# The recurrence joined to the mix stage, with the Fourier scaling and one layout moved on VectorE

**Profiler page.** One profiled execution on the slowest core, in us unless ns is written; L12 is line 12 of the kernel. 1 busy time (PEld: TensorE's weight loads), 2 busy tenths in 40 slices (PEclk: granted clock), 3 DMA queues, 4 the chain that ended last, 5 costly groups with the idle time before them and its releaser, 6 DMA issues.

```text
span 2006.8 us, 33615 instructions
## 1 busy us (share of the span) xinstructions
PE 1891.1 (94%) x13862; PEld 1003.6 (50%) x13862; DVE 764.0 (38%) x1546; ACT 476.8 (24%) x982; POOL 243.3 (12%) x295
## 2 busy tenths in 40 slices
PE   6999999999999999999899959988898999999997
PEld 2455775444444444434355438888733444444443
DVE  3551441111111100022332347766432888988001
ACT  3022552200000000033211544444322222221001
POOL 1150111000000000012000035465200000000000
PEclk9999799999999999999899979999999999999999
DMA  5421001233432223333311200000021222222222
GB/s 206 168 74 66 30 1 63 97 133 126 147 128 82 84 95 126 105 115 137 118 53 53 69 1 5 5 4 4 15 78 63 74 73 81 75 73 73 84 84 94
DMA packets 43861, 158.63 MB, mean 79 GB/s; under 512 B 5016, under 2 KB 5672, under 8 KB 42712
## 3 DMA queue, kind: packets, MB, share of 16 engines
q1 hardware_dynamic: 37440, 133.19, 19.7%
q10 hardware_dynamic: 6296, 23.58, 3.2%
HBM read 152.01 MB, written 6.31 MB: 79 GB/s over the span
## 4 chain that ended last, share of the span: by engine, by line
PE 88%; DVE 5%; ACT 5%; issue 1%; POOL 1%; DMA 0%; ACTq 0%; DVEq 0%; POOLq 0%
PE psum L330 46%; PE psum L1202 21%; PE psum L1990 2%; PE psum L1994 2%; PE psum L995 2%; PE psum L976 1%; PE psum L589 1%; PE psum L1152 1%; DVE mem L2149 1%; PE psum L963 1%; PE psum L1750 1%; PE psum L632 1%; PE psum L1342 1%; PE psum L2001 1%; DVE mem L2177 1%
## 5 line engine op out<-in xcount | busy, mean ns | idle before, releaser
L330 PE MATMUL psum<-mem 128*128 128x512 f32 (+1 forms) x2272 | 963.0, 582 | 30.3 <-DVE mem L483 15.3
L330 PEld LDWEIGHTS psum<-mem 128*128 128x128 f32 x2272 | 427.4, 190 | 536.4 <-issue 521.3
L1202 PE MATMUL psum<-mem 128*128 128x512 f32 x960 | 421.1, 598 | 4.1 <-DVE mem L2463 2.6
L1202 PEld LDWEIGHTS psum<-mem 128*128 128x128 f32 x960 | 181.7, 191 | 235.7 <-issue 228.0
L2544 DVE SCALAR_TENSOR_TENSOR mem<-mem 128x512 f32<-128x512 f32 x352 | 235.1, 746 | 0.0
L386 POOL TENSOR_TENSOR mem<-mem 128x512 f32<-128x512 f32 x24 | 30.4, 1267 | 1082.4 <-ACT mem L370 1082.0
L1990 PE MATMUL psum<-mem 64*64 64x64 f32 x1920 | 74.5, 222 | 11.7 <-DVE mem L2177 4.4
L1295 ACT ACTIVATE mem<-mem 128x512 f32<-128x512 f32 x22 | 13.9, 630 | 290.7 <-DVE mem L1311 290.7
L1231 DVE SCALAR_TENSOR_TENSOR mem<-psum,mem 128x512 f32 x16 | 12.0, 751 | 179.1 <-PE psum L1202 179.1
L1994 PE MATMUL psum<-mem 64*64 64x64 f32 x1920 | 71.2, 221 | 2.6 <-issue 2.4
L1990 PEld LDWEIGHTS psum<-mem 64*64 64x64 f32 x1920 | 65.0, 136 | 17.3 <-DVE mem L2177 10.0
(11 more groups left out here) (341 smaller groups left out, 1758.8 us busy)
## 6 DMA issues: line engine op xcount, KB each, us to landing
mem<-in_units SPq DMA_DIRECT2D x248, 512.0 KB, 3.4
mem<-in_cw ACTq DMA_DIRECT2D x2, 2048.0 KB, 10.3
mem<-in_wn ACTq DMA_DIRECT2D x1, 2048.0 KB, 8.7
bias_tiles<-bias_scratch ACTq DMA_DIRECT2D x1, 2048.0 KB
mem<-bias_tiles ACTq DMA_DIRECT2D x1, 2048.0 KB, 10.3
mem<-in_xT ACTq DMA_DIRECT2D x1, 2048.0 KB, 9.6
x_scratch<-mem ACTq DMA_DIRECT2D x1, 2048.0 KB, 8.7
mem<-x_scratch ACTq DMA_DIRECT2D x1, 2048.0 KB, 7.8
```

What stands on the lines that cost most here:

```text
L330: last = pe.matmul(dst, ring[:, slot, k, :], rhs(k), start=(k == 0), stop=(k == 7))
L1202: last = eng.matmul(ps[m % 4], ring[:, slot, k - 8 * part, :], rhs(k), start=(k == 0), stop=(k == ktiles - 1))
```

**Timings so far.**

| what | before |
|---|---|
| median of three runs | 2006.48 us |
| the profiled execution | 2008.59 us, span 2006.8 us |
| TensorE matmul busy | 1891.1 us (94%) |
| VectorE / ScalarE / GpSimd busy | 764.0 / 476.8 / 243.3 us |
| granted TensorE clock, mean | 0.976 |
| clock at 1137 to 1173, 1173 to 1182, 1182 to 1195 us | 1.00, 0.78, 0.50 |
| clock at 1195 to 1214, 1214 to 1232 us | 0.91, 1.00 |
| TensorE matmul busy in 1173 to 1195 us | 2.56 us |
| DMA in 1173 to 1195 us | at most 1% of the engines |

**Computes.**

```python
def fourier_mix(u, g):
    b, t, _ = u.shape
    uf = u.astype(jnp.float32).reshape(b, t, FOURIER_GROUPS, FOURIER_W // FOURIER_GROUPS)
    y = jnp.fft.fft2(uf, axes=(1, 3), norm="ortho").real
    return rms_norm_2(y.reshape(b, t, FOURIER_W), g).astype(u.dtype)
...
def rwkv_scan(prep, state0, readout):
    ...
    def step(s, inp):
        r_t, k_t, v_t, kk_t, a_t, w_t = inp
        sa = jnp.einsum("dbhij,dbhj->dbhi", s, kk_t)
        s = (s * w_t[..., None, :] - sa[..., :, None] * (kk_t * a_t)[..., None, :]
             + v_t[..., :, None] * k_t[..., None, :])
        y = jnp.einsum("dbhij,dbhj->dbhi", s, r_t) if readout else None
        return s, y

    return lax.scan(step, state0, xs)
...
    out = jnp.concatenate([fourier_mix(u[..., :FOURIER_W], f_g).astype(h.dtype), rw_l], axis=-1) @ w_out
```

**Modification.** The recurrence becomes a part joined to `mix`, so the barrier between the two is gone. In its place VectorE waits for the last low-rank read and for the Fourier sum, GpSimd for the last use of the rates, and TensorE for the root of the Fourier norm. VectorE's scaling of the four Fourier tiles moves from the end of `mix` to a place behind the first mask of the recurrence. The layout of the first iteration's second direction moves from GpSimd (`lay(1, 0)`) to VectorE (`lay_first`).

```diff
@@ mix, dve
                 for hp in range(4):
                     rates(hp)
-                eng.wait_ge(rooted, 1)
-                for ct in range(4):
-                    eng.scalar_tensor_tensor(fT[:, ct, :], fT[:, ct, :], col("fo_g", ct), rstd, ALU.mult, ALU.mult)
@@
-        @stage
+        @joined
         def rwkv():
@@ rwkv, pe
+                eng.wait_ge(sem("fo_rooted"), 1)
                 raw_beta(0)
@@ rwkv, dve
+                def lay_first():
+
+                    s, q, c = st_[1], e[1], chunk(1, 0)
+                    eng.wait_ge(q["exps"], 1)
+                    eng.tensor_tensor(sig[1][:, c], sig[1][:, c], kkC[:, c], ALU.mult)
+                    eng.tensor_tensor(kka[1][:, c], kka[1][:, c], s["e2"], ALU.mult)
+                    eng.tensor_tensor(kd[1][:, c], kd[1][:, c], s["e2"], ALU.mult).then_inc(q["laid"], 1)
@@
                 arrived(eng, "rwkv")
+                eng.wait_ge(sem("lr_read"), 8)
+                eng.wait_ge(sem("fo_summed"), 1)
                 for d in range(2):
                     scan(d, 0)
                 for d in range(2):
                     eng.memset(st_[d]["M"], 0.0).then_inc(both["moved"], 1)
                 scan(0, 1)
                 scan(1, 1)
+                lay_first()
                 mask_beta(0)
+                eng.wait_ge(sem("fo_rooted"), 1)
+                for ct in range(4):
+                    eng.scalar_tensor_tensor(fT[:, ct, :], fT[:, ct, :], col("fo_g", ct), rstd, ALU.mult, ALU.mult)
                 for d in range(2):
                     begin(d, 0)
@@ rwkv, pool
                 for d in range(2):
                     prev(d, 0)
-                for d in range(2):
-                    lay(d, 0)
+                eng.wait_ge(sem("lr_used"), 8)
+                lay(0, 0)
                 for d in range(2):
                     prev(d, 1)
```

**Predicted.** The prediction took one dependency chain across engines, not throughput, as the bound. Earlier scans, exponentials and layout bring the last begin 6.5 us sooner, later iterations only shifting: 2000.0 us, with 8 chances in 10 for 1994 to 2006.

**Effect.** Change in run time: -0.36%.

The changed kernel takes 1999.54 us, the median of nine runs (1997.21 to 2003.66), against 2007.21 us for nine runs of the kernel before (2000.28 to 2009.38). The ratio is 0.9964, with a 95% interval of 0.9951 to 0.9977: faster by 0.36%, 7.7 us. The profiled execution took 2000.82 us, with a span of 1999.0 us.

What follows compares the result with a forecast made beforehand.

Steps and rivals of the forecast that it cites:

- The limit at ScalarE: At the recurrence's exponentials: behind Ln and Exp in ScalarE's order, they start at about 1179.05 us, not 1183.88, 4.8 us earlier.
- The layout moved to VectorE: Second direction's layout, 1.9 us on GpSimd, runs beside the first's; both laid at about 1182.9 us instead of 1189.67.
- The scaling "mostly under the 3.0 us" of GpSimd: Ahead of begin on VectorE: Fourier scaling from 1184.6 to 1187.4 us, mostly hidden under GpSimd's two first inverses, 3.0 us.
- some slowing: GpSimd beside a busy VectorE: slowing allowed for, without a figure, in placing the last begin near 1188.2 us.
- The later iterations "should only shift": Recurrence after its first iteration: later iterations depend on the same chain and should only shift; no separate size given.
- The sum of 6.5 us: At the end of the joint: the last begin comes near 1188.2 us instead of 1194.76, 6.5 us gained.
- The way in which it could have been slower: At the joint: GpSimd and VectorE stretch each other, TensorE's clock returns later, about 2018 us; slower by over 0.5%: 0.05.

**Why the prediction was right, and which step in it was off.**

**The outcome, and its main cause.** The forecast was 2000.0 us, no more than 0.5% from the time before; measured were 1999.54 us and a ratio of 0.9964 (0.9951 to 0.9977), and 0.9979 (0.9966 to 0.9992) when the same kernel was timed again. The main cause is that the scans, and with them the exponentials, no longer wait for the Fourier norm and its scaling: the first scan starts 0.1 us after the last sigmoid of the gates instead of 6.92 us, and the recurrence's last preparatory step on VectorE (the begin) comes at 15.2 us instead of 19.7, the same in two traces of each kernel. That is 4.5 us, 0.22% of the time, won at the joint, the stretch from that sigmoid to that begin. It is the only part of the difference that is shown to come from the change.

**The barrier was no cause by itself: right in kind.** The forecast put the gain on the order of the work and gave the barrier no price of its own. With the barrier alone removed, and the scaling still ahead of the scans, the last begin came at 19.40 us, 0.29 us sooner than before. With the scaling moved and the layout split but the barrier put back it came at 17.56 us, 2.1 us sooner. Without the barrier it came at 15.2. Each wait hides behind the other: the scaling hid what the barrier cost, and removing the barrier paid 2.4 us only once the scaling was out of the way.

**The limit at ScalarE: right.** The scans could start 6.9 us earlier, but the forecast counted only 4.8 us, as the exponentials stand behind Ln and Exp, the root of the Fourier norm, in ScalarE's order. They started 3.86 us after the last sigmoid, against 8.81 before: 4.95 us. Both sets then ran back to back, at 3.86 and 4.57 us.

**The layout moved to VectorE: mis-sized.** The layout of the second direction was to run beside the first direction's, with both directions laid 7.8 us after the last sigmoid and the masks done at 9.5. Measured were 8.8 and 10.5. VectorE could have begun it at 5.4 us, when the exponentials ended, and began at 6.4, since the second iteration's two scans stand ahead of it in VectorE's order. They took 1.76 us together, where the first iteration's two took 1.27, and the forecast left them out. The layout itself ran for 2.45 us from its first start to its last end; begun at 5.4 it would have ended at 7.8, as forecast (an estimate), so the wait behind the scans is what was missing. VectorE's three operations took 0.80, 0.86 and 0.95 us beside GpSimd's layout of the first direction, 2.6 us in all, and GpSimd's own third operation and the one behind it were drawn out as well (0.82 and 0.91 us, where the same operations take 0.64 and 0.72 us alone). With this layout back on GpSimd the last begin came at 15.99 us: the move is worth 0.8 us.

**The scaling "mostly under the 3.0 us" of GpSimd: the step that failed.** The scaling was to run on VectorE for 2.75 us while GpSimd took 3.0 us for the two first inverses, and the last begin was to come 13.1 us after the last sigmoid, 6.5 us sooner than before. It took 4.15 us, and the inverses' four operations took 1.17, 1.05, 1.18 and 1.05 us instead of 0.73 each. With the scaling moved to the end of the recurrence these operations took 0.72 to 0.73 us again and the last begin came at 13.65 us, so the overlap costs 1.56 us. The forecast had allowed for "some slowing" without a figure; its sum leaves 0.5 us for it (9.5 us and the 3.06 us from the first inverse to the last begin make 12.6, not 13.1). The miss of 2.1 us adds up from these: 1.0 us at the layout and 1.6 at the scaling, less the 0.5 allowed for. The Trainium skill, page "SBUF — State Buffer", section "Who interferes with whom", says that a VectorE instruction with two inputs in SBUF contends with a GpSimd instruction that reads SBUF, and the scaling and the inverse are such a pair. This case agrees that they contend. The same page of the Trainium skill, section "SBUF: two separate sides", also has the loser of the shared ports block fully for the whole instruction. Here both sides were stretched by some 45 to 60% at once, and the eight operations took 4.7 us together where 2.74 and 2.9 us one after the other would make 5.6, so the measurement shows less than a full block.

**The later iterations "should only shift": true on the average, not in one trace.** At the first begin of the second iteration the changed kernel was 4.04 us ahead in the first pair of traces and 4.15 in the second (30.80 against 34.84 us, and 30.78 against 34.93). The rows of the first pair, before and after:

```profile
1209.91 0.45 DVE L2167 STREAM_TRANSPOSE mem<-mem 128x256 f32<-128x256 f32 x1 [0.24 <-PE psum L1990]
...
1204.80 0.45 DVE L2173 STREAM_TRANSPOSE mem<-mem 128x256 f32<-128x256 f32 x1 [0.25 <-PE psum L1987]
```

Behind it the traces scatter. From the last sigmoid to the last scan of the recurrence two traces of the kernel before took 207.57 and 210.34 us, and two of the changed one 203.43 and 206.59. The means differ by 3.9 us, and to the last copy of the recurrence by 3.1 us (273.19 and 275.30 us before, 269.41 and 272.85 after), the size of the 4.5 us of the joint or a little less, but one program differs from itself by 2 to 3 us.

**The total was near in part by luck.** The sum of 6.5 us was 2 us too high at the joint. The measured 7.7 us hold about 3 us more than the joint. In the profiled pair, 7.8 us apart, 3.78 us of the joint's gain stood at the end of the recurrence, 1.07 us lay ahead of any changed instruction, and 3.0 us lay in two pauses behind the recurrence, where TensorE ran at half clock, 0.50 of full, for less of the time (the mean matmuls 5.33 against 6.67 us, the first stretch of the output projection 49.30 against 50.99). The first of the two is at least partly chance: a second trace of the kernel before took 5.80 us for it. The half clock there lasted 6.8 us in both of these traces but began 0.8 us ahead of the matmuls in one and 2.5 us in the other; in both traces of the changed kernel it lasted 3.4 us. The second stayed: 49.30 us in both traces of the changed kernel, 50.74 to 50.99 us in the six others, among them two kernels that differ from the changed one by a single move on other engines (the scaling to the end of the recurrence, the second layout back to GpSimd). Whether the change sets these two lengths, or the traces happened to agree, stays open. The second timing of the changed kernel, 0.21% faster than before, is about what the joint alone would give.

**The timed ratios don't tell the parts apart.** With the barrier removed alone, with the barrier back, and with the second layout back the last begin came 0.29, 2.13 and 3.70 us sooner than before, and the kernels were faster by 0.15, 0.16 and 0.13% (3.0, 3.2 and 2.6 us). For the barrier alone that is 2.7 us more than the joint shows, with an interval of 0.2 to 6 us for the 3.0. So the shares above are read from the stretch between two events and not from the whole time.

**The way in which it could have been slower** did not come. It was that VectorE and GpSimd stretch each other and TensorE's clock stays down for longer, at 2018 us; no sum stood behind that figure. The first half came true and cost 1.6 us at the scaling, within a gain that it did not eat. The clock did the opposite, as the windows show (start and end us, length, busy us of the five engines, granted clock, DMA share, GB/s). In the kernel before, it came back to full in this window:

```profile
1197.00:1199.00 2.00, 1.82 (x38) 1.55 (x34) 1.65 (x5) 0.00 (x0) 1.48 (x3) 0.61 0.00 0
```

and in the changed one in this:

```profile
1193.00:1195.00 2.00, 2.00 (x48) 2.00 (x48) 1.78 (x4) 0.64 (x2) 0.69 (x1) 0.66 0.00 0
```

The recurrence's first level of matmuls on TensorE started 18.70 us after the last sigmoid before and 15.01 us after it now, and the return of the clock moved along with it, by about 3 us. In windows of half a us the clock was at 0.50 for 20.5 us around the joint in both traces of the kernel before, and for 17.1 us in both of the changed one.

**What to carry to other kernels.**

Ask of a barrier what would start first without it: if the first instruction behind it stands in the same queue as a long wait ahead of it, removing the barrier is worth next to nothing (0.29 us here) until that wait is moved as well. Work that is "hidden" under another engine's is hidden only if the two don't stretch each other: VectorE's scaling cost 1.56 us beside GpSimd's short chain and nothing beside TensorE's and ScalarE's last steps at the end of the recurrence. An effect of 0.2% is read from one stretch of the trace, counted from a common event, where it repeated to 0.01 us here; the whole time of one program scattered by more (1997.21 to 2003.66 us in nine runs). And list everything that stands ahead of a moved operation on its new engine: two scans ahead of the layout held it for 1.0 us.

**What the runs showed of the hardware that was not expected.**

- VectorE and GpSimd, both reading two operands from memory, stretch each other at the same time: 128x512 scalings of 0.69 us took 1.04 us each, and 128x256 operations of 0.73 us on GpSimd took 1.05 to 1.18 us.
- The same program's recurrence took 269.41 us in one trace and 272.85 us in another, at a granted clock of 1.00 from about 21 us after the last sigmoid on in both. The cause stays open.
- Around a pause of TensorE of the same length (3.7 us from the last copy of the recurrence to the mean matmuls) the half clock fell differently. In two traces of the kernel before it lasted 6.8 us, but 6.0 us of it in one and 4.2 us in the other lay behind the start of the eight matmuls, which took 6.67 and 5.80 us. Over eight traces they took 5.24 to 6.67 us. The Trainium skill, page "TensorE: Matmul & The Clock Gate", section "Part 1: The HAM clock gate (the "warmup" mystery)", says that the number of matmuls at half clock varies from run to run of one kernel; these two traces agree, as the shorter stretch at half clock behind the start goes with the shorter time.
